# A tuned two-block transformer kernel: order of the pool mixer's last residuals against a weight split, GpSimd sums for two norms, modulation rows moved, output scaling divided anew

## What was changed

In the pool mixer's last two output steps VectorE no longer splits one half of the second FFN's unit 1 in each: the first half comes after the last residuals, the second after the whole of norm 2. ScalarE makes that unit's high part ahead of the squares of the third step, not behind them. For norms 4 and 5 GpSimd adds all eight squares, and TensorE makes one product with ones in place of five. Modulation row 32 goes into the third output step, 33 to 35 behind the fourth, and the row sums from the end of the second FFN to its start. At the end VectorE scales three of four output halves, ScalarE one.

```diff
--- before.py
+++ after.py
@@ -75,6 +75,11 @@
...
 STAT = {4: 3, 5: 4}
+
+
+ADDS = {1: 3, 2: 3, 3: 7, 4: 7}
+ADDED = {1: 0, 2: 3, 3: 6, 4: 13, 5: 20}
+SUMMED = {0: 8, 1: 13, 2: 18, 3: 19, 4: 20}
@@ -485,14 +490,15 @@
...
                 else:
-                    for start, end in ((0, 1), (1, FB - 1)):
-                        with sp.Fori(start, end) as j:
-                            u = base + 2
-                            load_unit(u, gate[:, :, bass.ds(j * UC + UC, UC)], reps=j)
-                            load_unit(u + 1, up[:, :, bass.ds(j * UC + UC, UC)], reps=j)
-                            load_unit(u + 2, down[:, bass.ds(j * 2, 2), :], reps=j)
-                        if end == 1:
-                            load_ada(35)
+                    load_unit(base + 2, gate[:, :, UC:2 * UC])
+                    load_ada(35)
+                    load_unit(base + 3, up[:, :, UC:2 * UC])
+                    load_unit(base + 4, down[:, 0:2, :])
+                    with sp.Fori(1, FB - 1) as j:
+                        u = base + 2
+                        load_unit(u, gate[:, :, bass.ds(j * UC + UC, UC)], reps=j)
+                        load_unit(u + 1, up[:, :, bass.ds(j * UC + UC, UC)], reps=j)
+                        load_unit(u + 2, down[:, bass.ds(j * 2, 2), :], reps=j)
                 load_unit(base + 32, down[:, 2 * (FB - 1):2 * FB, :])
@@ -530,12 +536,12 @@
...
-                for m in range(1, 4):
+                for m in range(1, ADDS[k] + 1):
                     pool.wait_ge(sq_done, DC * k + m + 1)
                     if m > 1:
-                        pool.wait_ge(sqs_done, 3 * (k - 1) + m - 1)
+                        pool.wait_ge(sqs_done, ADDED[k] + m - 1)
                     first = sq[:, 0] if m == 1 else std[:, :]
-                    nc.gpsimd.tensor_tensor(std[:, :], first, sq[:, m], ALU.add).then_inc(sqs_done, 1)
+                    nc.gpsimd.tensor_tensor(std[:, :], first, sq[:, m % 4], ALU.add).then_inc(sqs_done, 1)
@@ -609,7 +615,7 @@
...
                     elif m >= 4 and k > 1:
-                        act.wait_ge(sqs_done, 3 * (k - 1) + max(m - 4, 1))
+                        act.wait_ge(sqs_done, ADDED[k] + max(m - 4, 1))
                     nc.scalar.activation(to, hT[:, m], ACT.Square).then_inc(sq_done, 1)
@@ -621,7 +627,7 @@
...
             def deviation(k):
-                act.wait_ge(ss_done, DC + 5 * k)
+                act.wait_ge(ss_done, SUMMED[k])
                 eps = tiny[:, 0:1] if k < 3 else tiny[:, 3:4] if k == 3 else tiny[:, 1:2]
@@ -631,7 +637,7 @@
...
                     if m >= 4:
-                        act.wait_ge(sqs_done, 3 * (STAT[k] - 1) + max(m - 4, 1))
+                        act.wait_ge(sqs_done, ADDED[STAT[k]] + max(m - 4, 1))
                     if k == 4:
@@ -800,11 +806,13 @@
...
                                 load_sqrt(k)
+                            if name == "pool" and j == 2:
+                                high(st["u"] + NS)
                             if name == "pool":
...
                                 input_high(5, range(2 * j, 2 * j + 2))
-                        if name == "causal" or j < 2 or j == 2 and name == "pool":
+                        if name == "causal" or j < 2:
                             high(st["u"] + NS)
@@ -904,11 +912,12 @@
...
             act.wait_ge(gained, 4)
-            for n in range(2):
-                to = xo[:, 1, 2 * n * UC:2 * (n + 1) * UC]
-                nc.scalar.activation(to, to, ACT.Copy, scale=fst[:, 2, 1:2]).then_inc(last_out, 1)
-                act.wait_ge(last_out, n + 1)
-                act.dma_start(out[0][P:2 * P, 2 * n * UC:2 * (n + 1) * UC], to).then_inc(out_sent, 16)
+            to = xo[:, 1, 0:2 * UC]
+            nc.scalar.activation(to, to, ACT.Copy, scale=fst[:, 2, 1:2]).then_inc(last_out, 1)
+            act.wait_ge(last_out, 1)
+            act.dma_start(out[0][P:2 * P, 0:2 * UC], to).then_inc(out_sent, 16)
+            act.wait_ge(res_out, 3)
+            act.dma_start(out[0][P:2 * P, 2 * UC:D], xo[:, 1, 2 * UC:D]).then_inc(out_sent, 16)
@@ -1220,8 +1229,8 @@
...
                             low(st["u"] - 1 + NS)
-                        elif name == "pool":
-                            low_half(st["u"] - (st["i"] == 3) + NS, st["i"] - 2)
+                        elif name == "pool" and st["i"] == 3:
+                            low_half(st["u"] - 1 + NS, 0)
                         if name == "causal" and st["i"] < 3:
@@ -1260,11 +1269,17 @@
...
+                if f == 1:
+                    copy_quad(32)
                 low(base + 3)
...
                 hidden_low(0)
+                if f == 1:
+                    quad_out(32, mod1_ps)
+                    dve.wait_ge(mod_done, MOD_UNITS)
+                    link(nc.vector.tensor_scalar(gate_h[:, 1], mod[:, 64:72], 0.5, None, ALU.mult))
                 if f == 0:
@@ -1300,12 +1315,7 @@
...
                     low(u + 5)
-                if f == 1:
-                    copy_quad(32)
-                    quad_out(32, mod1_ps)
-                    dve.wait_ge(mod_done, MOD_UNITS)
-                    link(nc.vector.tensor_scalar(gate_h[:, 1], mod[:, 64:72], 0.5, None, ALU.mult))
-                else:
+                if f == 0:
                     mod_out(8, mod1_ps, 4)
@@ -1363,6 +1373,7 @@
...
             normalise(2)
+            low_half(FFN_UNIT[1] + 1, 1)
             low(FFN_UNIT[1] + 2)
@@ -1380,9 +1391,9 @@
...
             dve.wait_ge(gained, 4)
-            for n in range(2):
-                to = xo[:, 0, 2 * n * UC:2 * (n + 1) * UC]
-                nc.vector.tensor_scalar(to, to, fst[:, 2, 0:1], None, ALU.mult).then_inc(res_out, 1)
+            for b, n in ((0, 0), (0, 1), (1, 1)):
+                to = xo[:, b, 2 * n * UC:2 * (n + 1) * UC]
+                nc.vector.tensor_scalar(to, to, fst[:, 2, b:b + 1], None, ALU.mult).then_inc(res_out, 1)
@@ -1398,7 +1409,7 @@
...
                 if m is None:
-                    pe.wait_ge(sqs_done, 3 * k)
+                    pe.wait_ge(sqs_done, ADDED[k + 1])
                 else:
@@ -1562,8 +1573,7 @@
...
                 if st["first"] and st["mixer"] != "pool":
-                    for n, m in enumerate((None, 4, 5, 6, 7)):
-                        sum_squares(STAT[k], m, n == 0, n == 4)
+                    sum_squares(STAT[k], None, True, True)
@@ -1763,9 +1773,11 @@
...
                             sums_within(k, 2 * j + m)
+                            if j == 2 and m == 0:
+                                quad_rows(32)
                     if k == 2 and j == 3:
                         sums_after(k)
-                        for a in (32, 33, 34):
+                        for a in (33, 34, 35):
                             quad_rows(a)
@@ -1839,6 +1851,7 @@
...
                     project_two(sc, (base % NS, (base + 1) % NS), k, ffn_used)
+                    quad_sums(32, mod1_ps)
                 gate(base + 2, 1)
@@ -1854,15 +1867,11 @@
...
                         mod_sum(8 + n, mod1_ps[:, 2 * n:2 * n + 2])
-                else:
-                    quad_rows(35)
                 for m, ins in down(base + 32, FB - 1, buf=1):
...
                         mod_sum(12 + n, mod2_ps[:, 2 * n:2 * n + 2])
-                    if f == 1 and m == 1:
-                        quad_sums(32, mod1_ps)
                 if f == 0:
```

## The computation

```python
mod = (silu(c) @ w_ada + b_ada)                  # 9 rows of 1024
sh1, sc1, gt1, sh2, sc2, gt2, sh3, sc3, gt3 = split(mod, 9)
n = rmsnorm(h, g_ffn1) * (1 + sc1) + sh1
h = h + 0.5 * gt1 * ((silu(n @ w1_gate) * (n @ w1_up)) @ w1_down)
n = rmsnorm(h, g_mix) * (1 + sc2) + sh2
h = h + gt2 * hybrid_mixer(n)                    # "pool" in the kernel
n = rmsnorm(h, g_ffn2) * (1 + sc3) + sh3
h = h + 0.5 * gt3 * ((silu(n @ w2_gate) * (n @ w2_up)) @ w2_down)
h = rmsnorm(h, g_final)
# second block
h = h + window_mixer(rmsnorm_2(h, norm_g[0]))
h = h + causal_mixer(rmsnorm_2(h, norm_g[1]))
out = rmsnorm_2(h, final_g)
```

## Where the time went without the edit

| | before |
|---|---|
| median of three runs | 743.51 us (739.37 to 752.68) |
| profiled execution, span | 737.9 us |
| TensorE busy | 707.5 us (96%) |
| VectorE busy | 487.3 us (66%) |
| ScalarE busy | 368.3 us (50%) |
| GpSimd busy | 67.0 us (9%) |
| HBM traffic | 206 GB/s over the span |

### One profiled run, no edit

One profiled execution on the slowest core, in us unless ns is written; L12 is line 12 of the kernel. 1 busy time (PEld: TensorE's weight loads), 2 busy tenths in 40 slices (PEclk: granted clock), 3 DMA queues, 4 the chain that ended last, 5 costly groups with the idle time before them and its releaser, 6 DMA issues.

```text
span 737.9 us, 14334 instructions
## 1 busy us (share of the span) xinstructions
PE 707.5 (96%) x6000; PEld 663.3 (90%) x6000; DVE 487.3 (66%) x740; ACT 368.3 (50%) x567; POOL 67.0 (9%) x65
## 2 busy tenths in 40 slices
PE   6599999999999999989999999999999999999996
PEld 4299999999998988869999999998988889988896
DVE  3469788877865446566545445457789976788843
ACT  4154434344354346647343343446666676666643
POOL 0000064000000690000000000001300001000000
PEclk9589999999998999999999999999999999999999
DMA  9998999999956763174656565563433333553301
GB/s 343 382 362 301 337 361 329 350 329 325 337 198 215 262 208 115 59 234 161 207 180 214 178 209 186 177 214 120 148 124 123 119 119 115 172 172 115 115 2 57
DMA packets 104293, 152.60 MB, mean 207 GB/s; under 512 B 2616, under 2 KB 88380, under 8 KB 104124
## 3 DMA queue, kind: packets, MB, share of 16 engines
q1 hardware_dynamic: 103876, 151.48, 59.7%
q10 hardware_dynamic: 376, 0.55, 0.2%
HBM read 150.97 MB, written 1.05 MB: 206 GB/s over the span
## 4 chain that ended last, share of the span: by engine, by line
PE 44%; DVE 7%; ACT 3%; issue 1%; ACTq 0%; DVEq 0%
PE acc L1394 6%; PE acc L1396 6%; PE acc L1395 6%; PE sc L1394 5%; PE sc L1395 5%; PE sc L1396 5%; DVE wlo L929 2%; PE acc L1699 1%; PE acc L1700 1%; PE acc L1701 1%; ACT whi L603 1%; PE stat L1405 1%; PE sc L1588 1%; DVE vp L1115 1%; ACT vp L730 1%
## 5 line engine op out<-in xcount | busy, mean ns | idle before, releaser
L929 DVE TENSOR_TENSOR wlo<-raw,whi 128x2048 fp32r<-128x2048 f32 x104 | 240.9, 2319 | 115.5 <-ACT whi L603 115.3
L603 ACT ACTIVATE whi<-raw 128x2048 fp32r<-128x2048 f32 x105 | 200.2, 1909 | 67.4 <-PE sc L1396 57.6
L1394 PE MATMUL sc<-nhi,whi 128*128 128x256 f32 x704 | 195.9, 278 | 2.0 <-DVE nlo L1354 1.6
L1395 PE MATMUL sc<-nlo,whi 128*128 128x256 f32 x704 | 195.5, 278 | 0.0
L1396 PE MATMUL sc<-nhi,wlo 128*128 128x256 f32 x704 | 195.4, 278 | 0.0
L1394 PEld LDWEIGHTS sc<-nhi,whi 128*128 128x128 f32 x704 | 133.4, 189 | 2.5 <-issue 2.5
L1395 PEld LDWEIGHTS sc<-nlo,whi 128*128 128x128 f32 x704 | 133.4, 190 | 0.0
L1396 PEld LDWEIGHTS sc<-nhi,wlo 128*128 128x128 f32 x704 | 133.3, 189 | 0.0
L1394 PE MATMUL acc<-nhi,whi 128*128 128x256 f32 x376 | 109.4, 291 | 0.8 <-DVE nlo L986 0.6
L1395 PE MATMUL acc<-nlo,whi 128*128 128x256 f32 x376 | 104.4, 278 | 0.0
L1396 PE MATMUL acc<-nhi,wlo 128*128 128x256 f32 x376 | 104.3, 277 | 0.0
(11 more groups left out here) (248 smaller groups left out, 1105.7 us busy)
## 6 DMA issues: line engine op xcount, KB each, us to landing
ada<-in_w_ada_dram SPq DMA_DIRECT2D x23, 1024.0 KB, 7.5
raw<-in_w_gate_dram SPq DMA_DIRECT2D x22, 1024.0 KB, 5.5
raw<-in_w_up_dram SPq DMA_DIRECT2D x22, 1024.0 KB, 6.0
raw<-in_w_down_dram SPq DMA_DIRECT2D x22, 1024.0 KB, 4.9
raw<-in_w_out_dram SPq DMA_DIRECT2D x12, 1024.0 KB, 4.9
raw<-in_w_in_b_dram SPq DMA_DIRECT2D x10, 1024.0 KB, 5.2
xo<-in_w_ada_dram SPq DMA_DIRECT2D x9, 1024.0 KB, 7.4
raw<-in_w_in_a_dram SPq DMA_DIRECT2D x9, 1024.0 KB, 5.3
```

The costliest lines, as they stand in the source:

```text
L603: nc.scalar.activation(whi[:, u % NS], raw[:, u % NS], ACT.Copy).then_inc(hi_done, 1)
L929: nc.vector.tensor_tensor(wlo[:, u % NS], raw[:, u % NS], whi[:, u % NS].bitcast(F32), ALU.subtract).then_inc(lo_done, 1)
L1394: mm(to, stat_hi, mov_hi, start=first, stop=False, skip_group_check=True)
L1395: mm(to, stat_hi, mov_lo, start=False, stop=False, skip_group_check=True)
```

## On the chip

Slower: a run takes 1.3% more time than it did.

| | before | after |
|---|---|---|
| median | 743.05 us (739.37 to 752.68, 4 runs) | 752.66 us (747.64 to 757.22, 4 runs) |
| ratio, with its 95% interval | | 1.0131 [1.0066, 1.0196] |
| profiled execution, span | 737.9 us | 745.7 us |
| TensorE busy | 707.5 us | 706.0 us |

The changed kernel is slower by 9.6 us in the medians, within the range that was given but three times the 3 us of the sum. TensorE is busy for as long as before: the time went into one long wait and into a slower succession of matmuls. A ratio leaves out executions over 1.5% above the fastest of their kernel; medians and spreads hold them all.

A forecast was written before the change was run, and what follows sets the result against it. The prediction took TensorE (96% busy) to bound the kernel and summed 7 - 3.5 - 0.5 + 0.5 - 0.4 to about +3 us, giving 746.5 us, range 740 to 754.

The forecast's parts named there:

- The late half makes TensorE wait: Start of the second FFN: TensorE starts about 5.4 us later, plus 1.5 us at the lower clock; loss about 7 us.
- the assumed 1.1 us: Norm ahead of the second FFN: residuals start about 1.1 us earlier, as the 1.22 us half no longer precedes them.
- TensorE's rate within the second FFN: Second FFN's matmuls: the sum held no term for a changed rate.
- Eight squares added on GpSimd save 3.5 us of products: Window and causal norms: four products of squares, 1.89 us, vanish from each; gain about 3.5 us together.
- The added sums stretch VectorE's nlo steps: Norms with added GpSimd sums: nlo steps take 0.90 us beside 0.48 us; loss 0.5 us.
- Row 35 taken from the FFN's end saves 0.5 us: Second FFN's end: row 35 costs 1.07 us, but VectorE and ScalarE bound the norm behind; gain counted 0.5 us.
- The third output half on VectorE saves 0.4 us: Kernel's end: VectorE's third output half gains 0.4 us.

## Afterwards

### Why the prediction had the direction but a third of the size

The prediction was 746.5 us, 3 us over before; the change took 752.66 us against 743.05 us, a ratio of 1.0131 [1.0066, 1.0196], and 1.0111 [1.0060, 1.0162] when measured again. Two things made the kernel slower, of like size. The first was foreseen: TensorE waits 7.75 us at the start of the second FFN for a half of a weight unit that VectorE now splits behind the norm, which costs about 5 us net. The second, and larger, was missing from the sum: behind the small row sums, placed after the FFN's first two units, the matmuls stand 117.7 ns apart in place of 113.3 ns, and over some 1,440 matmuls that is 6.3 us.

In the two profiled executions the 7.8 us between the spans (745.7 and 737.9 us) divide as follows. Up to the end of the pool mixer the execution after was 2.5 us ahead: the one before had the lower granted clock (0.50 to 0.67) from 229 to 237 us, at code that the change doesn't touch, and lost some 3.5 us by it, of which the moved modulation row 32 took 1.07 us back. From there to the second FFN's first product after takes 3.7 us more (12.85 for 9.16 us), to the window mixer's first rotation product 6.35 us more (200.09 for 193.74 us), to the causal mixer's first product nothing, over that mixer's first weight unit 0.16 us, and to the end under 0.2 us.

- **The late half makes TensorE wait, priced at 5.4 us later and 1.5 us at the lower clock, about 7 us.** The mechanism was right: with the halves alone moved in the kernel before, the wait was 7.76 us; with both halves put ahead of the norm in the changed kernel, the first product came 6.04 us sooner. The size was too large. The norm began 2.8 us earlier and not the assumed 1.1 us: the root of the sums followed 2.4 us behind TensorE's first product of sums, not 5.2 us. Of this 2.1 us is that VectorE's last residuals began 0.2 us behind that product and not 2.3 us, as neither half of the split stands ahead of them, and 0.7 us that the last sums ran at the full clock (1.13 us for four instructions, not 1.82). The net delay was 3.7 us, and the fourteen products at the lower clock cost 1.3 us. So 5 us, with 1.07 us for row 32 ahead of it.
- **TensorE's rate within the second FFN was taken as unchanged.** This is the step that failed, by leaving a term out. With the row moves alone in the kernel before, the stretch from the FFN's first product to the window mixer was 199.97 us in place of 193.74 us; with the rows put back in the changed kernel it fell from 200.09 to 194.56 us, although the long wait was still there; two spare products of 128 x 4 at that place, and nothing else, made it 200.55 us and the kernel slower by a ratio of 1.0062 [1.0013, 1.0111]. In eight profiled executions, of seven kernels, the spacing in this stage was 117.7 ns behind that place in all five with a small product there and 113.3 ns in all three without. In four of the five it was 113.3 ns right up to the small product; in the fifth, the changed kernel with both halves split ahead of the norm, it was 117.7 ns from the stage's start. Why small products leave the stream in a slower succession isn't shown. Nor are they the only way into it, as that fifth execution shows: the first FFN, the same code in every kernel, also ran slower in two of the eight (172 or 173 matmuls in 20 us, not 179), which is about 7 us. That may be part of why executions of one kernel differ so much, but each kernel's other executions left no trace to show it.
- **Eight squares added on GpSimd save 3.5 us of products.** Overstated by half or more. At the window norm the next weight product came 1.05 us behind the start of the products of sums, not 2.46 us: 1.4 us gained. At the causal norm nothing was: the products took 1.7 us before, and after the change TensorE waits 1.47 us at that place for VectorE's split of the next unit, so from the causal mixer's first weight product to that of its second unit it takes 7.80 us against 7.64 us. The products had stood in a gap that the weight split left anyway. These prices are read from the traces; no kernel had the GpSimd sums alone.
- **The added sums stretch VectorE's nlo steps.** Seen, and small: at the window norm one more at 0.56 us in place of 0.47 us and the last two at 1.44 us together in place of 0.95 us, while GpSimd's adds take 5.12 us for six. At the causal norm two steps take 0.66 us in place of 0.48 us, and VectorE's split that TensorE waits for there begins 0.17 us later behind the mixer's first weight product, which fits the 0.16 us lost there. The Trainium skill, "SBUF — State Buffer", section "Who interferes with whom", says that a VectorE instruction with two SBUF inputs contends with a GpSimd instruction that reads SBUF; these steps read hT and nhi, and the trace agrees: 0.90 us beside a GpSimd add, 0.48 us without.
- **Row 35 taken from the FFN's end saves 0.5 us.** From ScalarE's last weight split of the FFN to the end of the window mixer's first job it was 16.74 us after and 17.00 us before, so 0.3 us with all effects in it.
- **The third output half on VectorE saves 0.4 us.** ScalarE issues its last store 3.11 us behind the start of its last two squares, not 3.73 us, but the span ends some 6.8 us behind them in both: under 0.1 us.

Put together with these sizes: 3.7 + 1.3 + 1.1 for the wait, the clock and row 32, 6.3 for the spacing, less 1.4 for the window norm's sums and 0.3 for row 35, gives about 10.7 us, beside 9.6 us in the medians.

### What to carry to other kernels

When a helper engine's work is moved behind a norm, look up who counts on its last part: here a counter made a 1.2 us split the gate of a stage, and with that split ahead of the norm the stage's first product came 6.0 us sooner. Products taken from TensorE save nothing where the next product waits for something else; read the wait at that place first (1.7 us of products became 1.47 us of waiting). In a stage of matmuls without gaps, count the matmuls in equal windows before and after a change: a few per cent fewer, at the full granted clock and with no wait shown, is a cost that the tables of waits and busy time don't tell, and where a small product stands just ahead of a long gapless stage, a trace with it placed elsewhere is worth taking.

### What the runs showed of the hardware

- A stream of 128 x 256 matmuls, each with its own weights, runs at one of two spacings at the full granted clock, 113.3 or 117.7 ns, and keeps it through some 1,440 of them. The Trainium skill, "TensorE: Matmul & The Clock Gate", section "Wait — 56ns, not 53.3ns?", gives N / 2.4 GHz plus about 2.5 ns between matmuls that run back to back, which for 256 columns would be an estimated 109.2 ns; both spacings measured here are above it, and the measurement decides.
- Small products can change the spacing, in either direction. Two products of 128 x 4 (four instructions, 0.50 us) stood 17 times inside such a stream in the eight traces: the six times that it was at 113 ns ahead of them it was at 118 ns behind, and of the eleven times that it was at 118 ns ahead it was at 113 ns behind in ten. The kernel before has it at 507.75 us (118 ns ahead, 113 ns behind); the eleventh is the fifth execution above, 118 ns on both sides. No run shows what decides beyond that.
- After a gap of some 7.8 us ahead of the second FFN the granted clock was 0.50 for the first fourteen products (0.21 us apart); with a gap of 1.72 us in the same place it was 1.00 from the first one. The length of the gap alone doesn't settle it: before the change it was 0.50 from 326 to 328 us, behind a gap of 2.29 us.
